# A bank of its own for the second map's exponentials, a ring of two for the first attention's dense groups, and logarithms for the second block's key and query norms

## The chip, the cores and the metric

The kernel runs on one core of a Trainium2 chip. The metric is device microseconds for one execution: the median of three runs. TensorE (PE) multiplies matrices and writes its sums to PSUM, which has eight banks; VectorE (DVE) and ScalarE (ACT) read and write PSUM and the on-chip memory SBUF; GpSimd (POOL) splits weights; SyncE (SP) issues the loads. Each engine works through its own list in the order in which it was written, and waits on semaphores for the others.

## The reference, cut to what matters

Two transformer blocks on 512 positions of width 1024. The first has one layer, with three kinds of attention side by side; the second has two layers, with two kinds of attention and a pooling branch. The parts that the change touches:

```python
def rms_norm(x, g):                      # over the 64 columns of a head, for queries and keys
    y = x * lax.rsqrt(jnp.mean(x * x, axis=-1, keepdims=True) + EPS)
    return y * g

def diff_attention(q, k, v, lam, bias_tab):          # first block, first attention: two maps a head
    ...
        s = jnp.einsum('bqhcd,bkhcd->cbhqk', qi, k) * scale + bias
        p = jax.nn.softmax(jnp.where(mask, s, NEG_INF), axis=-1)
        w = p[0] - lam * p[1]
        return jnp.einsum('bhqk,bkhe->bqhe', w, v)

# second block, each of two layers
qf = rms_norm_2(q, gq) * (dh ** -0.5); kf = rms_norm_2(k, gk)
cum_logf = jnp.cumsum(jax.nn.log_sigmoid(f_logit), axis=1)      # forgetting_attention
```

## The kernel before, in words

**A plan in a row.** Python code writes one global list of steps with `put`, and each engine's program takes its own steps out of it, in that order. Nothing is reordered on the chip. `tick` counts a semaphore, and `HELD[bank]` notes which count frees a PSUM bank; `take(bank)` gives that count to the next user, who waits for it.

**Dense groups.** A projection is a group of eight chunks, each three matmuls on weights split in a high and a low part (L1196 to L1198). A stretch is two chunks, so a group has four. A *normed* group ends in a *root*, the rms norm of a query or key: ACT squares (L1399), PE sums over the head (L1255, into `SUM_BANK`), ACT takes the square root (L1407), DVE inverts in two parts (L1629) and multiplies (L1645). Only then (`qk_out`) is the group's bank free. A *plain* group is only copied by ACT (`plain_out`). The first attention's own output has a root too, the *differential* one: its product (L1639) goes through ACT (L1521) and DVE (L1642) into `br_a`, and `SUM_BANK` is held until that is done, so that the next sum waits for it.

**Rings.** Each stage has a ring of banks for its dense groups (`MIX_RINGS`); a group waits until the group that had its bank before has released it. A ring's place in its turn (`RING_AT`) goes on from one stage to the next where both use the same ring.

**Attention units.** A unit is one block of 128 queries of a pair of maps: PE scores (L1269), DVE bias and row minimum (L1669), ACT exponentials (L1426), DVE inverses, ACT probabilities (L1437 or L1441), PE transposes ("turn", L1286), ACT copies the transposed map (L1456), PE multiplies by the values ("pv", L1306 or L1311). In the first attention the second map's exponentials go back to score bank 1 in PSUM, and DVE subtracts them from the first map (L1684). `weave` lays the stage's dense groups between the steps ("beats") of these units, in proportion.

**Stages.** `att_a` (16 units, dense groups `bq`, `ck`, tokens `vbc`), then `att_b` (`cq`, the compression), then `att_c`, with branch merges as dense groups; the first block's rest; then for each of the second block's layers `att_a2` with eight normed groups (`qc`, `kc`), four plain ones (`u`), the forget gate `f`, and tokens, and `att_c2`. The forget gate's log-sigmoid runs on ACT as an exponential (L1476) and a logarithm (L1478) and goes on to a chain on DVE (L1812 to L1818).

**Tables.** ACT's functions come from tables. Where the next one needs another table, an ACT_TABLE_LOAD stands in the program ahead of it; the row of the profile has that activation's line.

## Time and profile before

| | |
|---|---|
| median of 3 runs | 3534.41 us (3533.99 to 3534.45) |
| profiled execution, its own time | 3532.03 us |
| its span | 3530.2 us |
| PE busy | 3413.2 us, 97% |
| DVE, ACT, POOL busy | 1196.1, 897.0, 2373.0 us |
| att_a | 96.5 to 240.2 us of the span |
| att_b | 240.2 to 331.4 us |
| att_c | 331.4 to 555.0 us |
| att_a2, layer 1 of 2 | 1464.4 to 1632.2 us |
| att_a2, layer 2 of 2 | 2720.5 to 2888.0 us |

Busy time is that in which an engine executes; the rest is idle. The stage borders are read from the first score and the last dense matmul of each. About 1.8 us of the profiled execution lie outside its span. The second layer repeats the first with the same waits, 1256.2 us later. A number in square brackets behind a row of a timeline is the engine's idle time ahead of it, with the instruction that ended it.

### The profile page before, as it was taken

To read this page: it belongs to the slowest core of one execution; us is meant where nothing else is said; L and a number is where in the kernel's file an instruction comes from. 1 tells how busy PE (TensorE), PEld (TensorE's weight loads), DVE (VectorE), ACT (ScalarE), POOL (GpSimd) and SP (SyncE) were. 2 spreads that over 40 slices of the span, in tenths; PEclk is the share of its full clock that TensorE was granted. 3 is DMA by queue.
4 is the path that set the end of the run, shared out by engine and by line. 5 is a ranking of instruction groups with operands and counts; after the bars stand their busy time and mean duration, and the time that the engine had idled before them with its cause. 6 is when DMAs were issued, how large, how long until landed. Compare 5 with 4: busy or idle time off the path is not lost.

```text
span 3530.2 us, 42234 instructions
## 1 busy us (share of the span) xinstructions
PE 3413.2 (97%) x17034; PEld 2741.6 (78%) x17034; DVE 1196.1 (34%) x2322; ACT 897.0 (25%) x1858; POOL 2373.0 (67%) x1242
## 2 busy tenths in 40 slices
PE   8878999999999999989999999999999899999999
PEld 6655777988898888657779888888887577788887
DVE  6554232433443234552223111332244531231111
ACT  2656552211120102354312000210012543221000
POOL 7514546787778776635677877687775546678775
PEclk9999999999999999999999999999999999999999
DMA  4212223354535442212233322254432222233232
GB/s 141 67 60 81 71 65 102 139 178 167 188 128 203 170 166 95 72 51 75 86 106 98 100 96 94 80 221 167 174 118 73 66 63 87 81 99 102 96 98 75
DMA packets 104771, 388.07 MB, mean 110 GB/s; under 512 B 12017, under 2 KB 12401, under 8 KB 98433
## 3 DMA queue, kind: packets, MB, share of 16 engines
q1 hardware_dynamic: 88272, 292.76, 25.5%
q10 hardware_dynamic: 16304, 92.62, 6.9%
q8 instruction: 135, 2.21, 0.3%
q14 instruction: 60, 0.48, 0.0%
HBM read 383.20 MB, written 2.13 MB: 109 GB/s over the span
## 4 chain that ended last, share of the span: by engine, by line
PE 89%; DVE 5%; ACT 4%; issue 1%; ACTq 0%; DVEq 0%
PE psum L1196 28%; PE psum L1198 27%; PE psum L1197 27%; PE psum L1269 2%; DVE rs_t L1629 2%; PE psum L1311 2%; PE psum L1286 2%; PE psum L1255 1%; DVE s_sb L1669 1%; ACT s_sb L1426 1%; ACT rs_t L1407 0%; ACT L1407 0%; ACT s_sb L1441 0%; ACT L1426 0%; DVE r L1645 0%
## 5 line engine op out<-in xcount | busy, mean ns | idle before, releaser
L1164 POOL TENSOR_TENSOR w_hi<-raw,ones 128x1024 fp32r<-128x1024 f32 (+2 forms) x593 | 1041.1, 1756 | 1000.0 <-PE psum L1198 992.1
L1167 POOL TENSOR_TENSOR w_lo<-raw,w_hi 128x1024 fp32r<-128x1024 f32 (+2 forms) x593 | 1317.8, 2222 | 46.6
L1196 PE MATMUL psum<-h_hi,w_hi 128*128 128x512 f32 (+2 forms) x2912 | 1141.5, 392 | 33.3 <-DVE r L1645 23.3
L1198 PE MATMUL psum<-h_hi,w_lo 128*128 128x512 f32 (+2 forms) x2912 | 1107.0, 380 | 0.0
L1197 PE MATMUL psum<-h_lo,w_hi 128*128 128x512 f32 (+2 forms) x2912 | 1106.5, 380 | 0.0
L1196 PEld LDWEIGHTS psum<-h_hi,w_hi 128*128 128x128 f32 (+1 forms) x2912 | 550.3, 189 | 170.6 <-issue 33.7
L1198 PEld LDWEIGHTS psum<-h_hi,w_lo 128*128 128x128 f32 (+1 forms) x2912 | 550.6, 189 | 106.2
L1197 PEld LDWEIGHTS psum<-h_lo,w_hi 128*128 128x128 f32 (+1 forms) x2912 | 551.2, 189 | 101.0 <-issue 6.7
L1196 PE MATMUL psum<-a_hi,w_hi 128*128 128x512 f32 (+1 forms) x1064 | 392.5, 369 | 0.0
L1197 PE MATMUL psum<-a_lo,w_hi 128*128 128x512 f32 (+1 forms) x1064 | 391.8, 368 | 0.0
L1198 PE MATMUL psum<-a_hi,w_lo 128*128 128x512 f32 (+1 forms) x1064 | 391.8, 368 | 0.0
L1894 DVE TENSOR_TENSOR psum<-g_sb,psum 128x512 f32<-128x512 f32 x120 | 83.5, 696 | 734.1 <-PE psum L1198 641.3
L1571 ACT ACTIVATE g_sb<-psum 128x512 f32<-128x512 f32 x120 | 71.7, 598 | 919.0 <-PE psum L1198 832.5
L1629 DVE RECIPROCAL rs_t<-rs_t 128x256 f32<-128x256 f32 x110 | 187.2, 1732 | 139.5 <-ACT rs_t L1407 139.4
L1197 PEld LDWEIGHTS psum<-a_lo,w_hi 128*128 128x128 f32 x1064 | 200.6, 189 | 33.6
L1196 PEld LDWEIGHTS psum<-a_hi,w_hi 128*128 128x128 f32 x1064 | 200.6, 189 | 33.5
L1198 PEld LDWEIGHTS psum<-a_hi,w_lo 128*128 128x128 f32 x1064 | 200.6, 188 | 33.2
L1903 DVE SCALAR_TENSOR_TENSOR x<-psum,res,x 128x512 f32<-128x512 f32 (+1 forms) x132 | 88.4, 670 | 357.4 <-PE psum L1198 357.4
L1578 ACT ACTIVATE a_hi<-psum 128x512 fp32r<-128x512 f32 x120 | 71.8, 598 | 494.4 <-DVE psum L1894 494.4
L1669 DVE CUSTOM_DVE_ANT_0 s_sb<-psum,bias_t 128x128 f32<-128x128 f32 (+3 forms) x224 | 100.5, 486 | 227.6 <-PE psum L1269 154.6
L1426 ACT ACTIVATE s_sb<-s_sb,row_min 128x128 f32<-128x128 f32 (+6 forms) x272 | 140.3, 517 | 146.9 <-DVE row_min L1669 143.6
L1759 DVE CUSTOM_DVE_ANT_0 ada_t<-ada_t,psum 128x1024 f32<-128x1024 f32 x144 | 167.7, 1214 | 0.0
(191 smaller groups left out, 3273.8 us busy)
## 6 DMA issues: line engine op xcount, KB each, us to landing
raw<-weights_dram SPq DMA_DIRECT2D x487, 512.0 KB, 3.4
ada_t<-ada_dram ACTq DMA_DIRECT2D x48, 1536.0 KB, 7.1
raw<-weights_dram SPq DMA_DIRECT2D x76, 256.0 KB, 2.7
raw<-weights_dram SPq DMA_DIRECT2D x32, 384.0 KB, 3.0
bias_t<-biases_dram ACTq DMA_DIRECT2D x36, 256.0 KB, 3.0
bias_t<-cum_dram ACTq DMA_DIRECT2D x16, 256.0 KB, 4.0
out_dram<-x SPq DMA_DIRECT2D x8, 256.0 KB, 2.0
raw<-weights_dram SPq DMA_DIRECT2D x4, 408.0 KB, 3.1
```

The costliest lines, as they stand in the source:

```text
L1164: nc.gpsimd.tensor_tensor(high, piece, ones[:, 0:1].to_broadcast([P, n]), ALU.mult)\
L1167: nc.gpsimd.tensor_tensor(w_lo[:, p % NR, 0:n], piece, high.bitcast(F32), ALU.subtract)\
L1196: mm(dst, lh, rh, start=first, stop=False)
L1197: mm(dst, lh, rl, start=False, stop=False)
L1198: return mm(dst, ll, rh, start=False, stop=last)
L1426: ins = fn(to, s, ACT.Exp, scale=-1.0, bias=row_min[:, r:r + 1], accum_out=row_sum[:, r:r + 1])
L1578: fn(a_hi[:, slot, :], bank(g.bank), ACT.Copy).then_inc(sem["act_hi"], 1)
L1629: v.reciprocal(r, r).then_inc(sem["qk_inverse"], 1)
L1669: ins = v.tensor_tensor_reduce(out=s[:, 0:w], in0=bank(SCORE_BANKS[half], w), in1=tile, scale=-1.0, scalar=sinks[:, half:half + 1] if o el ...
L1759: ins = v.tensor_tensor_reduce(out=part, in0=part, in1=c_bcast, scale=1.0, scalar=0.0, op0=ALU.mult, op1=ALU.add, accum_out=mod_raw[:, l, ...
L1894: v.tensor_tensor(bank(g.bank), g_sb[:, n % 2, :], bank(g.bank), ALU.mult)\
L1903: v.scalar_tensor_tensor(x[:, d, cs], bank(g.bank)[:, cs], res_of(which, d), x[:, d, cs], ALU.mult, ALU.add).then_inc(sem["x_added"], 1)
```

## The change

It has five parts.

1. **Bank.** The second map's exponentials of the first attention go to bank 3 (`MAP_BANK`) and no longer to score bank 1. Both score banks are released when the row minimum has read them, and no longer when the probabilities are done; bank 3 is released by the probabilities.
2. **Ring and order.** The ring of `att_a`'s dense groups loses bank 3 and keeps 6 and 7, which it now shares with `att_c`, `att_a2` and `att_c2`. The groups come in the order `bk`, `ck 0`, `bq 0`, `ck 1`, `bq 1`, four tokens, `bq 2`, `bq 3`, `ck 2`, `ck 4`; before, it was `bk`, `bq 0` to `bq 3`, `ck 2`, `ck 4`, `ck 0`, `ck 1`, four tokens.
3. **att_b's steps.** The exponentials of the next unit but one are issued ahead of the turn and the copy of the next one, as in `att_c`.
4. **Logarithms.** The eight roots of each `att_a2` are computed without square root and reciprocal: ACT adds eps and scales into PSUM, takes the logarithm, the exponential of minus half of it, and its square; DVE makes one Newton step with two instructions in place of the two reciprocals.
5. **Preload.** One table, with exponential and logarithm, is loaded ahead of each `att_a2`.

```diff
+MAP_BANK = 3
-MIX_RINGS = dict(att_a=(3, 6, 7), att_b=(3, 6, 7), att_c=(6, 7), att_a2=(6, 7), att_c2=(6, 7))
+MIX_RINGS = dict(att_a=(6, 7), att_b=(3, 6, 7), att_c=(6, 7), att_a2=(6, 7), att_c2=(6, 7))
...
-            HELD[SCORE_BANKS[0]] = HELD[SCORE_BANKS[1]] = ("probs" if kind == "att_a" else "row_min", u.n)
+            HELD[SCORE_BANKS[0]] = HELD[SCORE_BANKS[1]] = ("row_min", u.n)
...
+            if kind == "att_a":
+                u.map_before = take(MAP_BANK)
+                HELD[MAP_BANK] = ("probs", u.n)
...
-        if kind == "att_b":
-            out += [(lambda j=j: (scores(j), products(j)), w), (lambda j=j: (turns(j), copy(j)), w),
-                    (lambda j=j: (exps(j), low(j)), w), (lambda j=j: scale(j), w)]
...
-        elif kind in ("att_c", "att_c2"):
+        elif kind in ("att_b", "att_c", "att_c2"):
             out += [(lambda j=j: (scores(j), products(j)), w), (lambda j=j: (exps(j), low(j)), w),
                     (lambda j=j: (turns(j), copy(j)), w), (lambda j=j: scale(j), w)]
...
-    q = [normed((l, "qc", i), "query", (l, 2), ("r2", i), ring) for i in range(4)]
-    k = [normed((l, "kc", i), "key", (l, 3), ("r2", 4 + i), ring) for i in range(4)]
+    q = [normed((l, "qc", i), "query", (l, 2), ("r2", i), ring, True) for i in range(4)]
+    k = [normed((l, "kc", i), "key", (l, 3), ("r2", 4 + i), ring, True) for i in range(4)]
...
     jobs += chain
+    put("tables")
     weave("att_a2", l, jobs)
...
-    weave("att_a", 0, [ks[0]] + b + ks[1:] + token_groups(("vbc",), V_BC, "v_bc", ring)
+    weave("att_a", 0, [ks[0], ks[3], b[0], ks[4], b[1]] + token_groups(("vbc",), V_BC, "v_bc", ring) + b[2:] + ks[1:3]
           + [lambda: put("gates", TOTAL["plain_out"])])
...
-                fn(rs_t[:, q.n % 2, :], bank(SUM_BANK), ACT.Sqrt, **root_of(q.what)).then_inc(sem["qk_rooted"], 1)
+                r, mean = rs_t[:, q.n % 2, :], bank(SUM_BANK)
+                if not q.logs:
+                    fn(r, mean, ACT.Sqrt, **root_of(q.what)).then_inc(sem["qk_rooted"], 1)
+                    return
...
+                fn(mean, mean, ACT.Identity, **root_of(q.what)).then_inc(sem["act_chain"], 1)
+                E.settle()
+                fn(r, mean, ACT.Ln).then_inc(sem["act_chain"], 1)
+                E.settle()
+                fn(r, r, ACT.Exp, scale=-0.5).then_inc(sem["act_chain"], 1)
+                E.settle()
+                E.wait_ge("qk_out", q.n - 1)
+                fn(rs_t[:, (q.n + 1) % 2, :], r, ACT.Square).then_inc(sem["qk_squares"], 1)
...
-                    to = bank(SCORE_BANKS[1], w) if u.kind == "att_a" and half else s
+                    to = s
+                    if u.kind == "att_a" and half:
+
+                        E.wait_at(u.map_before)
+                        to = bank(MAP_BANK, w)
...
+                if q.logs and part == 0:
+                    E.wait_ge("qk_squares", q.squares)
+                    v.scalar_tensor_tensor(mean, mean, -0.5, rs_t[:, (q.n + 1) % 2, :], ALU.mult, ALU.mult)\
+                        .then_inc(sem["dve_chain"], 1)
+                    E.settle()
+                elif q.logs:
+                    v.scalar_tensor_tensor(r, mean, 1.5, r, ALU.add, ALU.mult).then_inc(sem["qk_rooted"], 1)
+                    E.wait_ge("qk_rooted", q.n)
```

ACT's row at the end of `att_a`, before: the last tokens' copies (`v_bc`), the differential root's square, the gates and its square root, ahead of `att_b`'s first exponentials.

```order
L1456 ACTIVATE pt_sb<-psum 128x128
L1414 ACTIVATE v_bc<-psum 128x408
L1399 ACTIVATE sq_t<-psum 128x512
L1401 ACTIVATE r_50<-psum 128x512
L1526 ACTIVATE gates<-v_bc 128x96
L1407 ACT_TABLE_LOAD
L1407 ACTIVATE rs_t<-psum,eps_t 128x512
L1521 ACTIVATE br_a<-psum 128x512
L1426 ACT_TABLE_LOAD
L1426 ACTIVATE s_sb,row_sum<-s_sb,row_min 128x129 x2
```

The same place now (`sq_t` the squares, `rs_t` the square roots; line numbers are those of the changed kernel):

```order
L1408 ACTIVATE sq_t<-psum 128x512
L1418 ACTIVATE rs_t<-psum,eps_t 128x512
L1481 ACTIVATE pt_sb<-psum 128x128
L1408 ACTIVATE sq_t<-psum 128x512 x2
L1410 ACTIVATE r_50<-psum 128x512
L1553 ACT_TABLE_LOAD
L1553 ACTIVATE gates<-v_bc 128x96
L1418 ACT_TABLE_LOAD
L1418 ACTIVATE rs_t<-psum,eps_t 128x512 x2
L1548 ACTIVATE br_a<-psum 128x512
L1451 ACT_TABLE_LOAD
L1451 ACTIVATE s_sb,row_sum<-s_sb,row_min 128x129 x2
```

Three roots now stand at the end, where there was one: that of `ck 2`, that of `ck 4`, and the differential one; and the gates stand between two square roots, with a table load on either side.

ACT in `att_b`, two units in a row, before:

```order
L1426 ACTIVATE s_sb,row_sum<-s_sb,row_min 128x257 x2
L1441 ACTIVATE s_sb<-s_sb,row_inv 128x256 x2
L1456 ACTIVATE pt_sb<-psum 128x2x256
L1399 ACTIVATE sq_t<-psum 128x512
L1426 ACTIVATE s_sb,row_sum<-s_sb,row_min 128x257 x2
L1441 ACTIVATE s_sb<-s_sb,row_inv 128x256 x2
L1407 ACT_TABLE_LOAD
L1407 ACTIVATE rs_t<-psum,eps_t 128x512
L1456 ACTIVATE pt_sb<-psum 128x2x256
```

The same place now:

```order
L1451 ACTIVATE s_sb,row_sum<-s_sb,row_min 128x257 x2
L1408 ACTIVATE sq_t<-psum 128x512
L1481 ACTIVATE pt_sb<-psum 128x2x256
L1466 ACTIVATE s_sb<-s_sb,row_inv 128x256 x2
L1418 ACT_TABLE_LOAD
L1418 ACTIVATE rs_t<-psum,eps_t 128x512
L1451 ACT_TABLE_LOAD
L1451 ACTIVATE s_sb,row_sum<-s_sb,row_min 128x257 x2
L1481 ACTIVATE pt_sb<-psum 128x2x256
```

The copy of one unit's transposed map (`pt_sb`) has changed places with the exponentials and probabilities of the next: it stood behind both, and now it stands between them.

ACT in `att_a2` from the first interleaved root to the forget gate's logarithm (`f_t`), before:

```order
L1407 ACT_TABLE_LOAD
L1407 ACTIVATE rs_t<-psum,eps_t 128x512
L1456 ACTIVATE pt_sb<-psum 128x1024
L1441 ACTIVATE s_sb<-s_sb,row_inv 128x256 x2
L1469 DMA bias_t<-biases_dram 128x512 x2
L1416 ACTIVATE r_51<-psum 128x512
L1426 ACT_TABLE_LOAD
L1426 ACTIVATE s_sb,row_sum<-s_sb,row_min 128x384 x2
L1474 ACTIVATE f_t<-f_t 8x512
L1476 ACTIVATE f_t<-f_t 8x512
L1478 ACT_TABLE_LOAD
L1478 ACTIVATE f_t<-f_t 8x512
```

The same place now:

```order
L1422 ACTIVATE psum<-psum,eps_t 128x512
L1424 ACTIVATE rs_t<-psum 128x512
L1426 ACTIVATE rs_t<-rs_t 128x512
L1429 ACTIVATE rs_t<-rs_t 128x512
L1481 ACTIVATE pt_sb<-psum 128x1024
L1466 ACTIVATE s_sb<-s_sb,row_inv 128x256 x2
L1494 DMA bias_t<-biases_dram 128x512 x2
L1438 ACTIVATE r_51<-psum 128x512
L1451 ACTIVATE s_sb,row_sum<-s_sb,row_min 128x384 x2
L1499 ACTIVATE f_t<-f_t 8x512
L1501 ACTIVATE f_t<-f_t 8x512
L1503 ACTIVATE f_t<-f_t 8x512
```

Four activations stand where a table load and a square root stood, and the two loads behind them are gone; the copies and probabilities that follow keep their order.

## Rows read from the trace of the kernel before

**Rows 1.** The page, part 1: busy time of each engine.

```profile
PE 3413.2 (97%) x17034; PEld 2741.6 (78%) x17034; DVE 1196.1 (34%) x2322; ACT 897.0 (25%) x1858; POOL 2373.0 (67%) x1242
```

**Rows 2.** Windows: stretch, length, busy PE, PEld, DVE, ACT, POOL, clock, DMA.

```profile
96.50:240.20 143.70, 115.89 (x531) 84.30 (x530) 73.50 (x140) 86.61 (x174) 53.51 (x35) 0.93 0.21 66
240.20:331.40 91.20, 71.75 (x428) 45.49 (x428) 48.69 (x131) 61.30 (x142) 33.34 (x28) 0.90 0.25 81
1464.40:1632.20 167.80, 152.67 (x763) 103.42 (x762) 80.88 (x153) 89.11 (x167) 84.75 (x45) 0.96 0.21 69
...
1561.00:1571.00 10.00, 5.19 (x17) 3.55 (x18) 4.85 (x5) 2.03 (x4) 0.16 (x1) 0.66 0.00 0
```

**Rows 3.** Waits of PE in att_a: total us, times, longest.

```profile
PE psum L1269 <- DVE s_sb L1684: 16.0, 10, 5.7
PE psum L1269 <- DVE row_min L1669: 5.7, 1, 5.7
```

**Rows 4.** Waits of PE in att_b.

```profile
PE psum L1286 <- ACT s_sb L1441: 11.3, 9, 2.9
PE psum L1311 <- ACT pt_sb L1456: 1.2, 2, 0.9
```

**Rows 5.** Waits of PE in att_a2 of the first layer.

```profile
PE psum L1196 <- DVE r L1645: 7.4, 3, 6.2
PE psum L1286 <- ACT s_sb L1441: 4.5, 1, 4.5
PE psum L1369 <- DVE pool_d L1801: 2.0, 1, 2.0
```

**Rows 6.** Timelines of ACT and DVE ahead of that 4.5 us wait: start, duration.

```profile
1488.84 1.28 ACT L1426 ACT_TABLE_LOAD   x1
1492.00 0.63 ACT L1476 ACTIVATE f_t<-f_t 8x512 f32<-8x512 f32 x1
1492.71 1.28 ACT L1478 ACT_TABLE_LOAD   x1
1494.00 0.63 ACT L1478 ACTIVATE f_t<-f_t 8x512 f32<-8x512 f32 x1
...
1496.54 2.08 DVE L1818 TENSOR_TENSOR_SCAN f_t<-f_t 8x512 f32<-8x512 f32 x1
```

**Rows 7.** Timelines of ACT, DVE and PE around the 6.18 us wait.

```profile
1559.52 1.28 ACT L1407 ACT_TABLE_LOAD   x1
1560.82 0.69 ACT L1407 ACTIVATE rs_t<-psum,eps_t 128x512 f32<-128x512 f32 x1
...
1561.61 3.37 DVE L1629 RECIPROCAL rs_t<-rs_t 128x256 f32<-128x256 f32 x2 [4.69 <-ACT rs_t L1407]
1565.01 0.75 DVE L1645 SCALAR_TENSOR_TENSOR r<-psum,lay,rs_t 128x512 f32<-128x512 f32 x1
...
1558.62 1.02 PE L1255 MATMUL psum<-sq_t,cst 128*128 128x512 f32 x2
1565.81 0.80 PE L1196 MATMUL psum<-h_hi,w_hi 128*128 128x512 f32 x1 [6.18 <-DVE r L1645]
```

**Rows 8.** Waits of PE from 203.0 to 240.2 us, less the 5.7 of rows 3.

```profile
PE psum L1269 <- DVE s_sb L1684: 3.7, 3, 1.6
PE psum L1286 <- DVE s_sb L1684: 1.3, 1, 1.3
PE psum L1255 <- ACT sq_t L1399: 0.9, 1, 0.9
```

**Rows 9.** Timelines of ACT and DVE at att_a's end.

```profile
238.21 0.60 ACT L1521 ACTIVATE br_a<-psum 128x512 fp32r<-128x512 f32 x1 [4.30 <-DVE psum L1639]
...
238.83 0.69 DVE L1642 TENSOR_TENSOR br_a<-psum,br_a 128x512 fp32r<-128x512 f32 x1 [0.66 <-ACT br_a L1521]
```

**Rows 10.** Timeline of PE where att_c begins.

```profile
325.77 0.50 PE L1196 MATMUL psum<-h_hi,w_hi 128*128 128x512 f32 x1
...
331.39 0.49 PE L1269 MATMUL psum<-k,r 64*128 64x128 f32 x4 [2.56 <-DVE row_min L1669]
```

More of the change, by code:

```diff
@@ L217, with new_root @@
     n: int = 0
+    logs: bool = False
     sum_before: tuple = None
+    inverses: int = 0
+    squares: int = 0
     out: int = 0
-def new_root(what, gain, dest, src):
-    q = Root(what, gain, dest, src, tick("qk_squared"))
+def new_root(what, gain, dest, src, logs=False):
+    q = Root(what, gain, dest, src, tick("qk_squared"), logs)
     for name in ("qk_summed", "qk_rooted", "qk_out"):
         assert tick(name) == q.n
-    tick("qk_inverse", PARTS)
+    if logs:
+        q.squares = tick("qk_squares")
+    else:
+        q.inverses = tick("qk_inverse", PARTS)
     put("qsq", q)
@@ L248, in new_root, with normed @@
     return q
-def normed(key, what, gain, dest, ring=BARE_RING):
+def normed(key, what, gain, dest, ring=BARE_RING, logs=False):
     def after(g):
-        q = new_root(what, gain, dest, g)
+        q = new_root(what, gain, dest, g, logs)
         READY[dest] = q.n
@@ L442 @@
     inv_before: tuple = None
+    map_before: tuple = None
     out: int = 0
@@ L573, in attend @@
         w = 1 + max([d.blocks for d in duos[max(0, j):j + 3]])
-        if kind == "att_b":
-            out += [(lambda j=j: (scores(j), products(j)), w), (lambda j=j: (turns(j), copy(j)), w),
-                    (lambda j=j: (exps(j), low(j)), w), (lambda j=j: scale(j), w)]
-        elif kind == "att_a":
+        if kind == "att_a":
             out += [(lambda j=j: scores(j), w), (lambda j=j: (exps(j), turns(j)), w),
                     (lambda j=j: (products(j), copy(j), scale(j)), 2 * w)]
-        elif kind in ("att_c", "att_c2"):
+        elif kind in ("att_b", "att_c", "att_c2"):
             out += [(lambda j=j: (scores(j), products(j)), w), (lambda j=j: (exps(j), low(j)), w),
@@ L1499, in _ @@
                     act.dma_start(lay[:, 1, :], layer_small[1]).then_inc(sem["late_loaded"], 16)
+                elif what == "tables":
+                    act.preload_act_table_set("natural_log_exp_and_others")
                 elif what == "lam":
@@ L1626, in inverse @@
                 w = S // PARTS
-                r = rs_t[:, q.n % 2, part * w:(part + 1) * w]
-                E.wait_ge("qk_rooted", q.n)
-                v.reciprocal(r, r).then_inc(sem["qk_inverse"], 1)
+                r, mean = rs_t[:, q.n % 2, :], bank(SUM_BANK)
+                if q.logs and part == 0:
[6 more added lines that the diff above has]
+                    E.wait_ge("qk_rooted", q.n)
+                else:
+                    r = rs_t[:, q.n % 2, part * w:(part + 1) * w]
+                    E.wait_ge("qk_rooted", q.n)
+                    v.reciprocal(r, r).then_inc(sem["qk_inverse"], 1)
             def root_out(q):
                 r = rs_t[:, q.n % 2, :]
-                E.wait_ge("qk_inverse", PARTS * q.n)
+                E.wait_ge("qk_inverse", q.inverses)
                 E.wait_ge("prep_loaded", 32)
@@ L1683, in inverses @@
                         s, w = s_sb[:, r, 0:u.width], u.width
-                        v.scalar_tensor_tensor(s, bank(SCORE_BANKS[1], w), row_scale[:, r + 1:r + 2], s, ALU.mult,
+                        v.scalar_tensor_tensor(s, bank(MAP_BANK, w), row_scale[:, r + 1:r + 2], s, ALU.mult,
                                                ALU.add).then_inc(sem["probs"], 1)
```

## The prediction

> **What bounds the kernel now.** Read the busy times first. PE is busy in 97% of the span [rows 1], so only two things can shorten it: PE's idle time, and stretches in which its clock is low. The stages show where both lie: att_a has 143.70 us with 115.89 busy, att_b 91.20 with 71.75, att_a2 167.80 with 152.67 [rows 2]. The rest of the program holds next to nothing. So the change can win at most the 27.8 + 19.5 us of idle of the first two and 2 x 15.1 of att_a2's two layers, and what the clock gives back. The waits then name who is late. In att_a it is mostly the probabilities (L1684), for which the next *score* waits, since both share a bank: 16.0 us in 10 waits [rows 3]. In att_b it is the probabilities again, for which the turn waits: 11.3 us [rows 4]. In att_a2 it is a root (L1645) and the probabilities behind the forget gate's chain [rows 5]. The clock last: in the ten microseconds around the 6.18 us wait the granted clock is 0.66 [rows 2], that is, the low level (1.2 of 2.4 GHz) for two thirds of the window, 6.8 us. Work in it takes twice its time, so a long wait costs its own length and up to 3.4 us behind it. Of shorter waits I count none of this.
>
> **Logarithms, att_a2.** A root before: square root 0.69, two reciprocals 3.37, product 0.75 [rows 7]. Now ACT runs four activations: the scaling into PSUM as the square root's 0.69, logarithm, exponential and square 0.63 each, as the forget gate's two [rows 6]; with three hand-overs of 0.04 (the forget gate's exponential ends at 1492.63 and the load behind it starts 0.08 later [rows 6]) 2.70 us, 2.0 more than before on ACT. DVE runs two products of 0.75 for the reciprocals' 3.37, 1.85 less. The chain itself thus gains nothing; what it gains is the loads. Where the square root's load stands ahead of it and ends before the sum, even that is nothing.
>
> Now by waits. *The 4.5 us* [rows 5, 6]: ACT loads a table at 1488.84 for the exponentials and again at 1492.71 for the logarithm, 1.28 each, and the scan on DVE, the row inverses and the probabilities come in a row behind them. With one table both go: 2.57 off the wait, 1.93 remain. The low clock behind it then mostly goes too: 1.7 us, between 0 and 3.4. *The 6.18 us* [rows 7]: the sum ends at 1559.64, but ACT loads until 1560.82. Without the load ACT starts right away: 1559.68 + 2.70 + 0.75 x 3 and two hand-overs give 1564.7 for the matmul that now starts at 1565.81, so 1.1 less. *The other two* waits for L1645 are 7.4 - 6.2 = 1.2 in sum [rows 5]: half goes, 0.6. Against that stands ACT's longer root ahead of probabilities and copies, 2.0 us eight times a layer. At q1's root the turn behind is 0.8 late, but PE waits 2.0 for the pool's product on DVE a little later [rows 5], and DVE is 1.85 earlier, so I take 0.2; were that cover gone, 0.8 at each of eight roots, 6.4 a layer. Sum a layer -2.57 - 1.7 - 1.1 - 0.6 + 0.2 = -5.8, for two -11.5, taken as **-11.4**; between -16 (no low clock left) and -3. The preload costs ACT one load where ACT idles, nothing.
>
> The load's price is what the trace shows: 1.28, and the logarithm starts 0.01 us behind it [rows 6]. The Trainium skill, page "ScalarE: Activation LUTs", section "What ACT_TABLE_LOAD costs", gives 1283 ns for the load and about 1380 ns of drain on top, 2.66 us a switch. The duration agrees; of a drain behind the load this trace shows nothing. By the page the 4.5 us would go whole.
>
> **att_a, early part.** A score no longer waits for the probabilities; the turn does, which stands one score and one stretch later, some 2 us. That takes the 5.7 to about 3.7 and most of the other nine, which are 1.1 us in the mean [rows 3], to nothing. But two banks instead of three make a normed group wait for the last root but one, and three such waits come in: `bq 1` on `bq 0`'s root, the second token on `bq 1`'s, and a sum behind a differential root, 2.5 + 3.3 + 2.3 us by laying the steps out with the durations above. By the same layout idle falls from 16.0 to 9.9, and with it some 3 us of low clock: -9. Bounds: -16 if the ring never binds, 0 if each of these three waits is 3 us longer.
>
> **att_a, its end.** Before, one root stood there: 5.7 us up to the second score of att_b [rows 3], and small waits of 5.9 from 203 us on [rows 8], 11.6 in all. Now three stand there, and four normed groups in a row fill two banks. The sum of `bq 3` waits for the differential root's ACT and DVE steps, 0.60 and 0.69 [rows 9], and for what is ahead of them: 2 us or more. `ck 4` needs the bank that `bq 3`'s root holds: its load, ACT's exponentials ahead of it, and 0.69 + 3.37 + 0.75: 6.6 us. The gates cost two loads, 2.6 us, ahead of `ck 4`'s root, and the differential sum stands behind it: 7.7 us. Then 4.4 of the 5.7. In all 20.7 us for 11.6, and the low clock of two more long waits, some 4 us: **+13**. Queued behind are, on PE, all of att_b's first scores, and on ACT its first exponentials. With -9 the stage comes to **+4**, between -3 and +10.
>
> **att_b.** Exponentials ahead of the turn: a unit's probabilities are ready one step earlier as seen from its turn, worth about a stretch of dense work, 1.5 us (two took 3.06 [rows 10]) against 1.3 in the mean of nine waits [rows 4]. Half of the 11.3 is a cautious share, -5.6. But the copy now stands behind the next exponentials and their table load (1.28), so the pv waits where it waited 1.2 in all [rows 4]: +2.6. Net **-3**, between -7 and +2.
>
> **The ring's turn.** att_a now uses bank 6 and 7 thirteen times, an odd number, so att_c starts in the other bank: the one that `cq 3`'s root holds. Before, two stretches ran from 325.77 to 328.83 under this root, and PE idled only 2.56 us behind them [rows 10]. Now at least the first of them has to wait: between 0 and +3.1, and I take **+2**, the two stretches coming later but other work (the turn) moving ahead by a little. POOL and SP bring token weights and masks forward; PE's waits name neither in any of these stages [rows 3 to 5], so nothing for that; were it to show, a token's stretch would start late by its own length, 1.5 us.
>
> **Sum.** +4 - 3 + 2 - 11.4 = -8.4. The profiled execution took 3532.03, 1.8 of it outside the span and 2.4 below the median of 3534.41. So 3523.6 on its own scale, and **3526.0** against the median.
>
> **Rivals.**
> *The end of att_a is worse.* The layout takes the roots as undisturbed. If ACT's copies and exponentials come in between twice more, att_a is +10; with att_b at 0 and the ring at +3 the sum is 10 + 3 - 11.4 = +1.6, 3536.0. For it: three roots on one DVE that needs 3.37 for each. Against: at the end no unit but the last is left to come between.
> *The logarithms gain nothing.* ACT's 2.0 us more per root delay copies and probabilities by as much as the loads saved: att_a2 0, and the sum 4 - 3 + 2 = +3, 3537.4. For it: ACT is the one that PE waits for in the 4.5 [rows 5]. Against: that chain holds no root, only the loads.
> *The ring of two binds everywhere (slower).* Between a group's end and the next use of its bank lies one other group, and thirteen groups share 143.70 us [rows 2], 11 each, less where they stand close. A root from the square to `qk_out` takes 0.63 + 1.02 + 1.28 + 0.69 + 3.37 + 0.75 = 7.7 [rows 6, 7] when nothing is ahead of it on ACT or DVE. From the point at which the units' own work there makes it longer than the other group, all five groups that follow a normed one in their bank wait. At 2.5 us and 1 of low clock each, on top of what I counted, att_a is +21 and the sum 21 - 3 + 2 - 11.4 = +8.6: 3543.0. Against: only two of the five stand close; plain and token groups let go of their bank after one copy.
> *att_a gains.* The end costs 5 rather than 13, since the waits overlap: att_a -4, sum -16.4, 3518.0.
> *The drain exists.* If each switch took 1.38 us more than its row, as that page has it, the remaining 1.93 of the 4.5 and 1.4 of the 6.18 would go in both layers: -6.7, 3519.3. Against: the 0.01 us behind the load.
>
> **How the numbers follow.** Forecast 0.53; worse end 0.15; logarithms nothing 0.11; att_a gains 0.10; the drain 0.04; ring binds 0.07. A measurement of this kernel can tell about 0.2%, 7.07 us, so faster means under 3527.3. The forecast's own range is 3520 to 3532, with some 0.37 below 3527.3 and 0.16 above. Faster: 0.37 + 0.10 + 0.04 = 0.51; same: 0.16 + 0.14 + 0.11 = 0.41; slower: 0.07 and 0.01 of the worse end, 0.08. The range from 3517 to 3538 leaves out the slower rival and the outer parts of the others.
>
> **What would show it.** Right: in att_a no score waits for L1684 any more and PE's longest waits lie at its end, for L1645 and L1642; in att_a2 no table load but the one at its start, the 4.5 at about 2, the 6.18 at about 5; in att_b the turn's wait halved and the pv's up. Wrong: att_a2's waits on probabilities or copies grown; long waits for L1645 in att_a's first half; att_a over 154 us or under 140.

## The result, and the profile after

The changed kernel takes 3508.85 us (median of 4 runs, 3508.68 to 3509.83) against 3534.26 of the kernel before: a ratio of 0.9929, interval 0.9912 to 0.9946, or 25.4 us less. The prediction was 8.4 us less, 3526.0, with a range from 3517 to 3538. The direction was right, the size was a third of the true one, and the time lies below the range.

The profiled execution of the changed kernel took 3509.83 us, its span is 3508.0. Page, part 1 (busy time of each engine; compare [rows 1]):

```profile
PE 3410.6 (97%) x17034; PEld 2739.3 (78%) x17034; DVE 1163.6 (33%) x2322; ACT 880.1 (25%) x1872; POOL 2370.3 (68%) x1242
```

DVE has 32.5 us less to do, about 2 for each of the sixteen changed roots, and ACT 16.9 less, since loads went and activations came. PE's work is the same. So what went is idle time and low clock.

Windows of the changed kernel by stage (stretch, length, busy time of PE, PEld, DVE, ACT, POOL, clock, DMA), for [rows 2]:

```profile
98.70:240.80 142.10, 116.49 (x531) 83.46 (x530) 75.90 (x140) 81.60 (x170) 53.56 (x35) 0.92 0.21 66
240.80:326.40 85.60, 66.01 (x414) 42.40 (x414) 45.23 (x127) 59.42 (x141) 33.36 (x28) 0.92 0.26 87
1462.40:1621.40 159.00, 150.77 (x761) 102.09 (x760) 64.95 (x153) 82.49 (x175) 83.44 (x45) 0.98 0.22 72
```

att_a2 fell from 167.8 to 159.0 us, with the clock from 0.96 to 0.98. att_a fell from 143.7 to 142.1, against a forecast of 4 more. (att_b's window ends with att_c's first wait, as in [rows 2], but holds 414 matmuls for 428, so the two lengths are not those of the same work.)

Waits of PE in the changed kernel, first att_a (98.7 to 240.9 us), for [rows 3, 8]:

```profile
PE psum L1205 <- DVE r L1682: 8.0, 3, 5.0
PE psum L1278 <- DVE row_min L1706: 6.4, 2, 4.6
PE psum L1264 <- DVE br_a L1679: 5.6, 2, 3.3
PE psum L1264 <- ACT rs_t L1418: 3.5, 1, 3.5
```

then att_b and the start of att_c (240.9 to 331), for [rows 4]:

```profile
PE psum L1320 <- ACT pt_sb L1481: 10.0, 8, 2.2
PE psum L1205 <- DVE r L1682: 5.1, 1, 5.1
```

then att_a2 of the first layer (1462.4 to 1621.5), for [rows 5]:

```profile
PE psum L1205 <- DVE r L1682: 5.5, 2, 5.0
PE psum L1295 <- ACT s_sb L1466: 1.8, 3, 0.9
```

Read these against the prediction. No score waits for probabilities in att_a any more; the ring's roots (L1682) and the sums behind the differential roots took their place. In att_b the wait moved from the turn to the pv. In att_a2 ACT loads one table, at its start (1463.15 us), the root's wait is the forecast 5.0, the 4.5 us are 0.9 and not 1.9, and the wait for the pool's product is gone, which the prediction had left standing. A fourth thing was not looked for: before, PE waited at the end of each att_c2 for `merged`. PE's waits from 1700 to 2000 us, kernel before:

```profile
PE psum L1196 <- DVE merged L1746: 1.6, 1, 1.6
```

In the changed kernel that view is empty.

The runs of one kernel spread: 58 runs of the kernel before, in three groups beside the experiments, went from 3529.8 to 3539.5 us. Profiles show one source of this in code that does not differ: a wait of 2.3 us near 41 us is followed by 3.4 us at the low clock in some and not in others (from 40 to 50 us the granted clock is 1.00 in the kernel before and 0.83 in the changed one). Below, the profiles are therefore read by stage, and a difference of 1.7 us that only the clock makes is left alone. "First block" is the time from att_a's first score to the second block's first score, "layer" from there to the next layer's first score: 1367.9 and 1256.2 us before, 1363.6 and 1245.8 after. A ratio is given as it was recorded, with its 95% interval; it is not always the quotient of the two medians beside it.

### The profile page after: what moved, and what is told of

The parts are those of the page before. It is cut to its first block, busy times and chain, and to the rows that moved or that the text cites. A ratio compares the mean times of both kernels' runs of the same rounds, so it can differ in the third digit from the quotient of the medians.

```text
span 3508.0 us, 42268 instructions
## 1 busy us (share of the span) xinstructions
PE 3410.6 (97%) x17034; PEld 2739.3 (78%) x17034; DVE 1163.6 (33%) x2322; ACT 880.1 (25%) x1872; POOL 2370.3 (68%) x1242
## 3 DMA queue, kind: packets, MB, share of 16 engines
q1 hardware_dynamic: 88272, 292.76, 25.4%
## 4 chain that ended last, share of the span: by engine, by line
PE 91%; DVE 4%; ACT 4%; issue 1%; ACTq 0%; DVEq 0%
PE psum L1205 28%; PE psum L1207 27%; PE psum L1206 27%; PE psum L1278 2%; PE psum L1320 2%; PE psum L1295 2%; DVE rs_t L1666 1%; PE psum L1264 1%; DVE s_sb L1706 1%; ACT s_sb L1451 0%; ACT s_sb L1466 0%; ACT L1418 0%; DVE r L1682 0%; PE psum L1256 0%; ACT L1451 0%
## 5 line engine op out<-in xcount | busy, mean ns | idle before, releaser
L1173 POOL TENSOR_TENSOR w_hi<-raw,ones 128x1024 fp32r<-128x1024 f32 (+3 forms) x593 | 1041.1, 1756 | 973.3 <-PE psum L1207 965.5
L1176 POOL TENSOR_TENSOR w_lo<-raw,w_hi 128x1024 fp32r<-128x1024 f32 (+3 forms) x593 | 1316.5, 2220 | 46.5
L1796 DVE CUSTOM_DVE_ANT_0 ada_t<-ada_t,psum 128x1024 f32<-128x1024 f32 x144 | 167.8, 1215 | 0.0
L1666 DVE RECIPROCAL rs_t<-rs_t 128x256 f32<-128x256 f32 x78 | 132.2, 1728 | 72.0 <-ACT rs_t L1418 71.9
```

Of the source, the lines that this page charges most:

```text
L1173: nc.gpsimd.tensor_tensor(high, piece, ones[:, 0:1].to_broadcast([P, n]), ALU.mult)\
L1176: nc.gpsimd.tensor_tensor(w_lo[:, p % NR, 0:n], piece, high.bitcast(F32), ALU.subtract)\
L1666: v.reciprocal(r, r).then_inc(sem["qk_inverse"], 1)
L1796: ins = v.tensor_tensor_reduce(out=part, in0=part, in1=c_bcast, scale=1.0, scalar=0.0, op0=ALU.mult, op1=ALU.add, accum_out=mod_raw[:, l, ...
```

## The experiments

**Logarithms alone.** The kernel before with parts 4 and 5.

```diff
-    q = [normed((l, "qc", i), "query", (l, 2), ("r2", i), ring) for i in range(4)]
+    q = [normed((l, "qc", i), "query", (l, 2), ("r2", i), ring, True) for i in range(4)]
...
+    put("tables")
     weave("att_a2", l, jobs)
```

> The kernel before with parts 4 and 5 alone (logarithms in the two att_a2, one preload). Theory A (three separate sources: the logarithms are worth what att_a2 lost, 8.8 and 8.0 us by the two profiles; the 1.58 us wait for `merged` in each att_c2 belongs to the ring's turn): -16.8, so 3517.5, with the wait for `merged` still 1.6 in both layers. Rival B (a freer DVE takes away everything that went in the second block, the wait for `merged` too): -20, 3514, with that wait gone.

3516.6 us (ratio 0.9955, 0.9939 to 0.9972). First block 1367.4, layer 1247.5: 8.7 less; from the second layer's first score to the end of the span it is 8.5 less. The wait for `merged` stands; PE from 1700 to 1800 us of this run:

```profile
PE psum L1205 <- DVE merged L1782: 1.6, 1, 1.6
```

So the logarithms are worth two thirds of the result, some 17 us by the profile (18.0 by the medians, 3534.59 beside them), and the wait for `merged` is not theirs. Theory A holds.

**Parts 1 to 3 alone.** The changed kernel without logarithms.

```diff
...
-    k = [normed((l, "kc", i), "key", (l, 3), ("r2", 4 + i), ring, True) for i in range(4)]
+    k = [normed((l, "kc", i), "key", (l, 3), ("r2", 4 + i), ring) for i in range(4)]
...
-    put("tables")
```

> The changed kernel with square roots and reciprocals back (parts 1 to 3 alone). Theory A: first block -4.3 as by the two profiles, the two waits for `merged` gone, -3.2: about -7.5, 3526.8; att_a2 as before, 167.8 us. Rival B: the first block's -4.3 alone, 3530.0, and the waits for `merged` stay. My own prediction had the first block at +3: 3537.

3529.17 us (0.9987, 0.9978 to 0.9997). First block 1364.6, 3.3 less; the waits for `merged` are gone; layer 1254.6, 1.6 less. The time lies between the two theories, 5.4 us under the kernel before measured beside it; the rows decide for A.

**The ring moved on by one place.** The kernel before, with one line ahead of att_c.

```diff
+    RING_AT[(6, 7)] = RING_AT.get((6, 7), 0) + 1
     ring = MIX_RINGS["att_c"]
```

> The kernel before, with the ring of banks 6 and 7 moved on by one place ahead of att_c, and nothing else. Theory A: the wait at att_c's start grows from 2.56 to about 5.1 us, the two waits for `merged` (1.58 each) go: +2.6 - 3.2 = -0.6, 3533.7. Rival B: +2.6, 3536.9, with the waits for `merged` still there. The prediction said +2 here and nothing in the layers.

3531.46 us (0.9992, 0.9982 to 1.0001). The waits for `merged` are gone and a layer takes 1254.4, 1.8 less. But the wait at att_c's start did not grow. PE there, in this run:

```profile
333.28 0.49 PE L1278 MATMUL psum<-k,r 64*128 64x128 f32 x4 [2.60 <-DVE row_min L1705]
335.32 0.69 PE L1295 MATMUL psum<-cst,s_sb 128*128 128x128 f32 x2 [1.55 <-ACT s_sb L1465]
```

It is the wait of [rows 10] again, on the same row minimum, and the second wait is there in the kernel before as well:

```profile
333.43 0.46 PE L1286 MATMUL psum<-cst,s_sb 128*128 128x128 f32 x2 [1.55 <-ACT s_sb L1441]
```

With three banks in att_a, `cq 3` comes to lie in bank 3, which att_c does not use; so att_c's first bank is free wherever its ring stands. In the changed kernel att_b's ring of three starts anew, `cq 3` lies in bank 7, and only then does the turn matter. Theory A was right on `merged` and wrong on this.

**The turn taken back for att_c.** The changed kernel, moved on by one place ahead of att_c and again ahead of the second block.

```diff
+    RING_AT[(6, 7)] = RING_AT.get((6, 7), 0) + 1
     ring = MIX_RINGS["att_c"]
...
+    RING_AT[(6, 7)] = RING_AT.get((6, 7), 0) + 1
     for l in range(2):
```

> The changed kernel with the ring moved on by one place ahead of att_c and once more ahead of the second block, so that att_c starts in the bank that it had before and the layers keep theirs. Theory A: the 5.13 us wait at att_c's start falls to some 2.5: -2.6, 3506.3. Rival: that wait is for the last root itself, whichever bank is next, and nothing moves: 3508.9.

3507.54 us (0.9928, 0.9914 to 0.9943), first block 1362.5 against 1363.6. The 5.13 became 2.60, but 1.55 came back behind it, as in the kernel before and in the run above: the root that held the bank is the one that the row minimum and the probabilities stand behind on DVE. So of the 2.6 expected 1.0 is there in the waits, and 1.3 between the medians, which is less than two such runs can tell apart.

**att_b's steps alone.** The kernel before with part 3.

```diff
-        if kind == "att_b":
-            out += [(lambda j=j: (scores(j), products(j)), w), (lambda j=j: (turns(j), copy(j)), w),
...
-        elif kind in ("att_c", "att_c2"):
+        elif kind in ("att_b", "att_c", "att_c2"):
...
```

> The kernel before with part 3 alone (att_b's exponentials ahead of the turn). By the two profiles att_b lost 2.4 us of waits and some low clock: about -4, 3530.6, the turn's waits of 11.3 us gone but for 2, the pv's up from 1.2 to some 8. The rival is the copy behind the exponentials: it gives back as much as the turn gains, 0, 3534.6. The prediction had -3.

3531.54 us, 1.8 below the kernel before beside it, a ratio of 0.9998 (0.9989 to 1.0008): no difference by the runs. By its profile the first block is 1363.0, 4.9 less, and the last layer with what follows 3.6 longer, where PE is busy 3.6 us longer for the same 3897 matmuls of code that did not change. PE's waits from 240.4 to 330 us:

```profile
PE psum L1316 <- ACT pt_sb L1476: 8.7, 7, 2.2
PE psum L1361 <- ACT cmp_g L1564: 2.8, 1, 2.8
PE psum L1291 <- ACT s_sb L1461: 2.6, 2, 1.5
```

The turn's 11.3 us [rows 4] are 2.6, the pv's 1.2 are 8.7. The sum fell by 1.2 only. The compression's wait fell by 1.3, 2.8 for 4.1, and PE's busy time in the stage by 1.2, 70.58 for 71.75 [rows 2], with the clock at 0.91 for 0.90; about 1 us of the 4.9 is idle time that these views do not name.

**Bank, ring and order alone.** The kernel before with parts 1 and 2.

```diff
-MIX_RINGS = dict(att_a=(3, 6, 7), att_b=(3, 6, 7), att_c=(6, 7), att_a2=(6, 7), att_c2=(6, 7))
+MIX_RINGS = dict(att_a=(6, 7), att_b=(3, 6, 7), att_c=(6, 7), att_a2=(6, 7), att_c2=(6, 7))
...
+                        E.wait_at(u.map_before)
+                        to = bank(MAP_BANK, w)
```

> The kernel before with parts 1 and 2 alone (bank, ring and order of att_a). Theory: att_a -1.7 as the two profiles say, the two waits for `merged` gone, -3.2, att_c's start 1 us later: -3.9, 3530.7. Rival (what the prediction had): att_a +4, with the ring +2 and nothing in the layers: +6, 3540.6.

3534.07 us against 3533.38 (1.0005, 0.9995 to 1.0014). First block 1370.1, 2.3 more; att_a, up to the end of its last long wait, 143.5 against 143.7. The rest lies behind att_a, 1.0 of it at att_c's start, where one wait of 5.12 stands for 2.56 and 1.55. The waits for `merged` are gone here too. PE's waits in att_a of this run (98.2 to 242 us):

```profile
PE psum L1207 <- DVE r L1684: 7.9, 3, 4.9
PE psum L1280 <- DVE row_min L1708: 7.4, 2, 5.5
PE psum L1266 <- DVE br_a L1681: 5.7, 2, 3.4
PE psum L1266 <- ACT rs_t L1420: 3.5, 1, 3.5
```

By themselves these parts are worth nothing that can be measured, although 3.2 us of waits for `merged` went with them. The gain and the loss that the prediction set against each other are both there, and about equal.

**The same with the old order.**

```diff
-    weave("att_a", 0, [ks[0], ks[3], b[0], ks[4], b[1]] + token_groups(("vbc",), V_BC, "v_bc", ring) + b[2:] + ks[1:3]
+    weave("att_a", 0, [ks[0]] + b + ks[1:] + token_groups(("vbc",), V_BC, "v_bc", ring)
```

> Bank and ring of two as in the change, but the dense groups of att_a in the order of before: seven normed groups in a row. If the ring of two is what costs and the order is what pays for it, each of the seven pairs in one bank waits 1.5 to 2.5 us for a root: 10 to 17 us more than with the new order, 3541 to 3548. If the bank alone decides, the end of att_a is as short as before and the waits for probabilities are gone: -9, 3525.

3533.78 us (0.9999, 0.9989 to 1.0008). Neither case came. Seven normed groups in a row wait four times for a query's root, 8.8 us in all, and the short end is there, 5.7; but probabilities are waited for again, now by the turn (L1297). PE in att_a (98.6 to 242 us):

```profile
PE psum L1207 <- DVE r L1684: 8.8, 4, 4.8
PE psum L1297 <- DVE s_sb L1723: 5.9, 3, 3.0
PE psum L1280 <- DVE row_min L1708: 5.7, 1, 5.7
```

The order moves waits from the end to the start and back; it does not take them away.

**Loads gone, reciprocals kept.** The kernel before with ACT's logarithm, but the exponential of plus one half, and DVE's two reciprocals as they were.

```diff
+    put("tables")
     weave("att_a2", l, jobs)
...
-                fn(rs_t[:, q.n % 2, :], bank(SUM_BANK), ACT.Sqrt, **root_of(q.what)).then_inc(sem["qk_rooted"], 1)
...
+                fn(mean, mean, ACT.Identity, **root_of(q.what)).then_inc(sem["act_chain"], 1)
+                E.settle()
+                fn(r, mean, ACT.Ln).then_inc(sem["act_chain"], 1)
+                E.settle()
+                fn(r, r, ACT.Exp, scale=0.5).then_inc(sem["qk_rooted"], 1)
```

> The kernel before with the table loads taken out of att_a2 and DVE's work left as it was: ACT takes the root as the exponential of half the logarithm, DVE makes its two reciprocals. If the loads are what counts: the 4.5 us wait at 1 to 2, the low clock behind it gone, and all of the logarithms' 8.7 us a layer but the 1.1 of the 6.18 wait: -15, 3519.5. If DVE's 1.85 us a root count as much (it comes later and runs into GpSimd's split again): the 1.99 for the pool's product stays, the 6.18 is 6.4, some -5 a layer: -10, 3524.6.

3538.6 us (1.0014, 1.0005 to 1.0024): slower than the kernel before, which neither theory had. PE's waits in its att_a2 (1462.7 to 1633 us), for [rows 5]:

```profile
PE psum L1203 <- DVE r L1668: 8.1, 2, 6.3
PE psum L1376 <- DVE pool_d L1824: 4.7, 1, 4.7
PE psum L1276 <- DVE row_min L1692: 1.8, 1, 1.8
PE psum L1293 <- ACT s_sb L1460: 1.8, 1, 1.8
```

The 4.5 us wait is 1.8, close to the 1.93 that the prediction left, though not by the loads alone: the forget gate's scan takes 1.21 us here for 2.08 [rows 6], for a reason that the next section gives. But the pool's product is waited for 4.7 instead of 2.0, and one more root and a row minimum are waited for 1.8 each. PE's sum of the root in front of that wait, then DVE and GpSimd:

```profile
1516.73 1.02 PE L1262 MATMUL psum<-sq_t,cst 128*128 128x512 f32 x2
...
1523.60 0.75 DVE L1668 SCALAR_TENSOR_TENSOR r<-psum,lay,rs_t 128x512 f32<-128x512 f32 x1
1524.27 1.26 DVE L1817 TENSOR_TENSOR pool_s<-pool_s,cst 128x16 f32<-128x16 f32 x1
1525.56 0.42 DVE L1819 TENSOR_SCALAR pool_s<-pool_s 128x496 f32<-128x496 f32 x1
1526.01 2.71 DVE L1824 TENSOR_TENSOR pool_d<-pool_s,r 128x512 f32<-128x512 f32 x1
...
1523.60 1.89 POOL L1171 TENSOR_TENSOR w_hi<-raw,ones 128x1024 fp32r<-128x1024 f32 x1 [4.65 <-PE psum L1205]
1525.57 2.60 POOL L1174 TENSOR_TENSOR w_lo<-raw,w_hi 128x1024 fp32r<-128x1024 f32 x1
```

Two DVE instructions begin while GpSimd splits weights. The first ends as the split does, the second 0.55 us behind it: 1.26 us for 16 columns that take 0.17 elsewhere, 2.71 for a subtraction that takes 0.69. They stand there because this root is longer: ACT needs 1.96 us for three activations (1517.79 to 1519.75), where the kernel before needed the square root's 0.69, its table load having run while PE was still summing. So DVE's products come 1.3 us later behind the sum than before, and the splits do not.

**Half the reciprocals.** The kernel before; the second reciprocal of each of the sixteen roots does one column of 256, so half of the positions of these norms are left uninverted. All table loads stay.

```diff
-                r = rs_t[:, q.n % 2, part * w:(part + 1) * w]
+                end = part * w + 1 if part and q.gain[0] in (0, 1) and q.gain[1] in (2, 3) else (part + 1) * w
+                r = rs_t[:, q.n % 2, part * w:end]
```

> The kernel before with the second half of the reciprocals of the sixteen roots in the two att_a2 left out (one column is done for 256): 1.65 us less of DVE a root, all table loads kept. It leaves out part of the computation. With the run that took the loads away and kept the reciprocals this closes the square of loads and DVE. If DVE's time is the cause of what the prediction missed: the 1.99 for the pool's product goes, the 6.18 is 4.5, the 4.5 stays with its low clock: some 5 us a layer, -10, 3524. If only both together bring something (a DVE that is early meets ACT's loads): the pool's 1.99 stays or ACT takes its place, -1.65 a layer, -3, 3531.

3522.44 us (0.9964, 0.9951 to 0.9977), 11.7 less. PE's waits in its att_a2 (1467 to 1636 us):

```profile
PE psum L1196 <- DVE r L1646: 4.6, 1, 4.6
PE psum L1286 <- ACT s_sb L1441: 4.5, 2, 4.3
```

The pool's wait is gone and the root's is 4.6, as expected. So less time on DVE brings 11.7 by itself, the loads (with two of ACT's three further activations) nothing or worse, 3538.6 against 3533.4, and both together, with ACT's longer root, 18.0. The three do not add up, because they do not change the same thing: from the sum to its product a root is 1.6 us shorter here, 1.3 longer in the run above, and in the changed kernel as long as before. The next section shows what that does.

**Without att_a's part.** Parts 3 to 5 and the ring moved on ahead of the second block; att_a as before.

```diff
...
+    RING_AT[(6, 7)] = RING_AT.get((6, 7), 0) + 1
     for l in range(2):
         m = layer(l, m)
```

> Parts 3 to 5 and the ring moved on by one place ahead of the second block, with att_a as before (three banks, old order, exponentials in the score bank). From the runs so far: att_b -4.9 by its profile, logarithms -17.3, the two waits for `merged` -3.2, in all -25.4: 3508, as fast as the whole change, if bank, ring and order of att_a bring nothing. If they bring the 1.7 us that the profile of the changed kernel has for att_a and more with the low clock: 3511 to 3513.

3508.49 us (0.9926, 0.9909 to 0.9942), as fast as the whole change. By this run, what the change gains in the first block is att_b's, and what att_a's part brings beyond that is the place of a ring.

**Logarithms in att_a and att_b too.** The changed kernel with the turn taken back for att_c (and moved on again ahead of the second block), and fifteen more roots by logarithms: `bq`, `bk`, `ck`, `cq` and the four differential ones.

```diff
-    b = [normed(("bq", i), "query", ("small", "gain", 2), ("r1", i), ring) for i in range(4)]
+    b = [normed(("bq", i), "query", ("small", "gain", 2), ("r1", i), ring, True) for i in range(4)]
...
-                new_root("differential", ("small", "subln", 0), ("r0", u.pair), u)
+                new_root("differential", ("small", "subln", 0), ("r0", u.pair), u, True)
...
+    put("tables")
     weave("att_a", 0, [ks[0], ks[3], b[0], ks[4], b[1]] + token_groups(("vbc",), V_BC, "v_bc", ring) + b[2:] + ks[1:3]
-          + [lambda: put("gates", TOTAL["plain_out"])])
+          + [lambda: (put("gates", TOTAL["plain_out"]), put("tables"))])
...
         put("cgelu", g)
+        put("tables")
...
```

> The changed kernel with the ring put right for att_c and with logarithms for the roots of att_a and att_b too (four differential ones among them), one table ahead of att_a, again behind the gates and behind the compression. If DVE's reciprocals are what the waits in att_a's two-bank ring and at its end hang on, 1.85 us less for each of fifteen roots and no table loads in them: att_a and att_b 6 to 12 us shorter, 3496 to 3502. If ACT's 2.0 us more a root delays the probabilities and copies there, where ACT has more to do (61 of att_b's 91 us): nothing or worse, 3507 to 3512.

3501.71 us (0.9908, 0.9894 to 0.9923): the fastest, 32.5 us under the kernel before beside it and 7.1 under the changed kernel. First block 1357.6. Its att_a in two windows, to be held against the changed kernel's below it:

```profile
96.40:200.00 103.60, 97.51 (x477) 71.34 (x477) 43.95 (x120) 65.52 (x163) 52.88 (x34) 1.00 0.24 80
200.00:241.00 41.00, 25.32 (x92) 15.85 (x91) 16.47 (x42) 20.16 (x42) 0.52 (x2) 0.79 0.08 26
```

```profile
98.70:200.00 101.30, 92.62 (x446) 67.86 (x445) 52.19 (x110) 65.13 (x144) 51.74 (x31) 0.98 0.24 75
200.00:247.00 47.00, 28.99 (x98) 18.88 (x98) 28.65 (x44) 18.96 (x36) 1.82 (x4) 0.74 0.11 39
```

Up to 200 us PE now waits 6.1 us in all at full clock. The end is still poor.

**The same with the old att_a.** Three banks, old order, exponentials in the score bank.

```diff
-MAP_BANK = 3
-MIX_RINGS = dict(att_a=(6, 7), att_b=(3, 6, 7), att_c=(6, 7), att_a2=(6, 7), att_c2=(6, 7))
+MIX_RINGS = dict(att_a=(3, 6, 7), att_b=(3, 6, 7), att_c=(6, 7), att_a2=(6, 7), att_c2=(6, 7))
...
```

> The same logarithms in att_a and att_b, but with att_a's three banks, its old order and the exponentials in the score bank. Scores wait for probabilities there, and those for ACT, which gets 2.0 us a root more but loses two loads: if the bank of its own pays only where roots are quick, this is slower than the run beside it by 3 to 8 us, 3500 to 3508; if not, the same as it.

3508.64 us (0.9925, 0.991 to 0.994): 6.9 more than the run beside it, and no better than without the fifteen logarithms (3508.49). PE in its att_a (96 to 235.2 us):

```profile
PE psum L1278 <- DVE s_sb L1720: 10.6, 8, 2.6
PE psum L1278 <- DVE row_min L1705: 7.2, 1, 7.2
```

So bank, ring and order are worth some 7 us where roots are by logarithm (four runs each, 3501.5 to 3504.0 against 3504.6 to 3510.8, so the size is rough), and nothing that these runs can tell where they are not.

## Why the prediction was wrong

**The logarithms: -11.4 said, about -17.5 measured.** Two of the steps held. The chain of a root gains nothing, as was said: from the start of a root's sum on PE to the pool's subtraction behind that root on DVE, the kernel before takes 6.92 us and the changed kernel 6.91 (rows below). And the loads are worth what was said: from the first load [rows 6], or the exponentials that now stand in its place, to the start of the scan it was 7.70 us and is 5.11, 2.59 less for the 2.57 said.

The failed step is another: the prediction took two waits on DVE's work as fixed and did not ask what made them. The 2.0 us for the pool's product were kept as cover for a late turn, at +0.2 in all, and the scan's 2.08 us stayed in the 1.93 that was to remain of the 4.5. In both DVE stood behind a GpSimd weight split. Kernel before, PE, DVE and GpSimd in front of the wait for the pool's product [rows 5]:

```profile
1522.90 1.02 PE L1255 MATMUL psum<-sq_t,cst 128*128 128x512 f32 x2
...
1529.82 2.29 DVE L1801 TENSOR_TENSOR pool_d<-pool_s,r 128x512 f32<-128x512 f32 x1
...
1529.67 1.89 POOL L1164 TENSOR_TENSOR w_hi<-raw,ones 128x1024 fp32r<-128x1024 f32 x1 [4.56 <-PE psum L1198]
```

and the changed kernel:

```profile
1515.44 1.02 PE L1264 MATMUL psum<-sq_t,cst 128*128 128x512 f32 x2
...
1520.39 1.09 PE L1295 MATMUL psum<-cst,s_sb 128*128 128x128 f32 x8 [0.53 <-ACT s_sb L1466]
...
1522.35 0.69 DVE L1838 TENSOR_TENSOR pool_d<-pool_s,r 128x512 f32<-128x512 f32 x1
...
1522.96 1.89 POOL L1173 TENSOR_TENSOR w_hi<-raw,ones 128x1024 fp32r<-128x1024 f32 x1 [5.33 <-PE psum L1207]
```

Before, the split began 0.15 us ahead of the subtraction, and the subtraction took 2.29 us. Now the subtraction begins 0.61 us ahead of the split and takes 0.69. It is not the subtraction that moved. The split did: it starts when PE is done with earlier weights, and PE has just waited 0.53 us for probabilities that stand behind ACT's longer root. So the late turn, which the prediction feared, is what took the split out of the way. That the two cross by a few tenths of a microsecond is luck. The same place in four kernels, in us behind the start of the sum:

| | subtraction begins | split begins | PE waits for the product |
|---|---|---|---|
| before | 6.92 | 6.77 | 1.99 |
| changed | 6.91 | 7.52 | 0 |
| loads gone, reciprocals kept | 9.28 | 6.87 | 4.67 |
| half the reciprocals | 5.33 | 6.77 | 0 |

With half the reciprocals DVE comes early enough; with the loads gone and the reciprocals kept it comes 1.3 us later, and the 16-column product ahead of the subtraction meets the split already. So DVE's shorter part is needed to make up for ACT's longer one, and what it is worth depends on where the splits fall.

The scan is the other place. GpSimd beside the scan of [rows 6] in the kernel before:

```profile
1495.47 2.08 POOL L1164 TENSOR_TENSOR w_hi<-raw,ones 128x1024 fp32r<-128x1024 f32 x1 [3.82 <-PE psum L1198]
```

and ACT and DVE in the changed kernel:

```profile
1486.75 0.60 ACT L1451 ACTIVATE s_sb<-s_sb,row_min 128x384 f32<-128x384 f32 x1
...
1491.86 1.21 DVE L1855 TENSOR_TENSOR_SCAN f_t<-f_t 8x512 f32<-8x512 f32 x1
```

With the two loads gone the scan is over before the split, which begins at 1493.52, and takes 0.87 us less: most of the step from the forecast 1.9 to 0.9. The Trainium skill, page "SBUF — State Buffer", section "SBUF: two separate sides", says that DVE and GpSimd share one pair of ports as an exclusive lock, which a DVE instruction with two inputs in SBUF needs as well, so that whoever comes second waits for the other's whole instruction. These rows agree: the subtraction and the scan, both with two inputs in SBUF, ended 0.55 and 1.07 us behind the split that they met.

For one layer this adds up. The 4.5 us wait lost 3.60 (2.57 said), the 6.18 lost 1.16 (1.1 said), the pool's place gained 1.99 less 0.53 (a loss of 0.2 said), the other roots 0.7 (0.6 said), and another turn waits 0.37 more. The clock gave back 2.15 and not 1.7: from the turn behind the 4.5 us wait to the next product with the values, PE took 5.20 us (1499.89 to 1505.09) and now takes 3.05. Together 8.7, as measured.

**att_a: +4 said, -1.7 in the profile of the changed kernel.** The early part was put too low at -9. Idle time up to 200 us fell by 7.5 where I had 6, and the low clock shrank from about 17 us to about 4, an estimate from the clock of the two windows, which gives back some 6; I had taken 3 for that. The clock of att_a up to 200 us, kernel before, against the 0.98 of the window above:

```profile
96.50:200.00 103.50, 87.35 (x375) 60.62 (x375) 57.73 (x106) 67.08 (x131) 51.68 (x31) 0.92 0.21 66
```

The end comes to about +12 by difference, near the +13 said, but by two errors that met: its waits of 3.3, 5.0, 3.5 and 4.6 are 16.4 us where 20.7 were said, and by the same estimate the low clock took the rest. One of the steps was wrong in kind. I let the differential sum wait for `ck 4`'s whole root, 7.7; the row says `ACT rs_t L1418`: the sum bank is free once the square root has read it, 3.5. The runs are less kind than the profile: the changed kernel and the one without att_a's part are 0.4 us apart.

**att_b: -3 said, -4.9 by the profile of that part alone,** by the way that was told: turn down, pv up. The runs cannot tell it from nothing.

**The ring's turn: +2 said, about +1 measured at att_c's start, and -3.2 missed.** The place was right, the cause incomplete (`cq 3` lies in att_c's first bank only since att_b's ring starts anew). That the layers would not change was the failed step: I looked at the stages that share the ring, and not at the third branch's merge behind att_c2, whose first group takes its bank from another ring (5, 6, 7). Before, that was the bank of att_c2's last group, which DVE had still to add into `merged`; with the turn moved it is the other one. That this came out as a gain was luck too. The sentence that the rest of the program holds next to nothing hid it: PE was idle for 117.0 us in all, and the stages counted hold 77.5 of them.

**Sum.** Missed are 6 in the layers' att_a2, 3.2 for `merged`, 2 in att_b by its profile, and 6 in att_a and the ring's turn, if the run without att_a's part is the measure: 17. The rivals fared no better, since each gave a longer time than 3508.9. "The logarithms gain nothing" came true only where DVE keeps its reciprocals, and by way of the splits. The drain is not there: two loads less shorten the way to the scan by 2.59 us, which is twice 1.28 to within 0.03.

## What to carry to other kernels

Before you carry a duration or a wait over into a forecast, ask whether it is the instruction's own: the same form elsewhere in the trace tells (0.69 against 2.29). If it is not, what counts is which of two instructions starts first, and a few tenths of a microsecond either way decide; a forecast has to lay out that order for both engines. Two savings that are each worth little or nothing (table loads; a bank of one's own) can be worth much beside a third (quick roots), so take them apart in both directions before dropping one. When a ring gets another length, look up which bank each of the following stages ends and starts in, those with a ring of their own too.

## What the runs showed of the hardware

- A DVE instruction with two inputs in SBUF that starts during a GpSimd weight split ends shortly behind the split, however small it is: a product of 16 columns 0.04 us behind it (1.26 for 0.17), the 128x512 subtraction 0.55 (2.29 and 2.71 for 0.69), the scan 1.07 (2.08 for 1.21). Row minima, which read PSUM, and copies, with one input, did not lengthen inside a split (0.52 and 0.14 us at 1498.61 and 1499.55 of the kernel before). The changed kernel still has such meetings where nobody waits: its 16-column product at 1495.99 takes 2.22.
- Taking away table loads of 1.28 us each and adding activations can make a kernel slower: 3538.6 against 3533.4 in the runs beside it. At the pool's product the load had cost nothing, and the added activations set DVE's work 1.3 us later, into two splits.
- The low clock costs about as much as the waits: behind the 4.5 us wait it cost 2.15 us, and in att_a's early part idle fell by 7.5 us and the clock gave back some 6 more, by the estimate above.
